# Slot weights of a loop's first pair made during its up products, two early pieces asked for ahead of the row gathers, norm rows and states loaded behind the loop

## Chip, cores and metric

One Trainium2 chip, one core. The metric is device microseconds of one launch; the time before is 1139.62 us, the median of three runs (1132.14 to 1140.8).

## What is computed

One inference step of a two-layer model over 384 tokens (128 context, 256 latent), width 1024. Layer 0 mixes with a gated linear attention, layer 1 with an mLSTM; each is followed by a mixture of experts (MoE) with 32 experts, of which a token takes two in one group. All is float32.

```python
for l in range(2):
    mod_c, mod_l = modulation(c_ctx, ...), modulation(c, ...)        # shift, scale, gate
    y = gla(h) if l == 0 else mlstm(h)                               # states in and out
    x = layernorm(ALPHA * x + mod[2] * y, ln_g[l, 0], ln_b[l, 0])
    h = x * (1 + mod[4]) + mod[3]
    # hierarchical MoE: 32 experts, comb[token, expert] has two entries other than 0
    hid = silu(h @ w_gate[e]) * (h @ w_up[e]) * comb[:, e]
    moe = sum over e of hid @ w_down[e]
    x = layernorm(ALPHA * x + mod[5] * moe, ln_g[l, 1], ln_b[l, 1])
```

## The kernel before

The program is written out by hand for the five engines; the order in the text of an engine's function is its order on the chip, and semaphores tie the engines together. Weights come in pieces of 128 x 2048 floats (1024 KB). SyncE's queue (SP) asks for them in the order of the text.

**The expert loop.** Each layer has a loop over 16 pairs of experts. An expert has three pieces: the first half of its gate and up weights (piece 0), the second half (piece 1) and the down weights (piece 2). The ring in SBUF has one slot for each of the six pieces of a pair, so a piece of pair i+1 can be asked for when that slot's piece of pair i has been used. `bring(i, u, j)` is the request for piece j of expert u of pair i. Pair 1 is an exception: both its pieces 0 and one piece 1 go to other tiles (`early_up`: the tiles zT, hT and st0), which are free at that time, so that pair 1 need not wait for pair 0's slots; pair 2 then takes those ring slots early.

TensorE (PE) runs, for each pair, `up_first` (16 products of 64 slots by 512 columns with pieces 0, L1229), `up_second` (the same with pieces 1), a turn of the hidden rows (L1238), `add_step` (adds an earlier pair's output rows to their tokens, L1253) and `down` (two halves of the output, L1246, into banks 6 and 7). Bank 6 holds the up products too, so the next pair's `up_first` waits until VectorE has read the first half of the down product (`ya_sb`).

VectorE (DVE) does, for each pair: `keep_hidden` (SiLU times up, L2370), `bring_x` for the next pair (copies the pair's slots into xs, L2335, at an offset that two register loads read, L2338), `keep_y` (mixes the two gate rows by the pair's slot weights, L2382, and multiplies the down product's halves by that, L2375: ya_sb and yb_sb), `cut_y` (splits the rows for the addition) and `pair_weights` of the next pair (L2422 to L2439: which token each slot holds, and with what weight). ScalarE (ACT) makes the SiLU (`gate`, L1775), copies the turned hidden rows (`keep_hidden`, L1779), scales one gate row by a weight's sum (`mix_gates`, L1802) and cuts rows.

**Ahead of the loop.** TensorE routes; ScalarE stores the 384 hidden rows to DRAM (h_store, three blocks, L1746), GpSimd (POOL) gathers the rows of 768 slots from there in six blocks (L633) as soon as their token numbers (`toki`) are known, TensorE turns them, and pair 0's first up product starts. Behind the gathers POOL asks for two 1 MB tables that both belong to the second norm of the layer: `gate_row` (the gates that the loop mixes) and `ln_row` (the norm's own factors). `xg_ready` tells that all slots and the routing rows are in place.

**Ahead of layer 1.** Its recurrent states (`st_ml`, 1028 KB) go to tile st0, which holds a piece of pair 1 of layer 0 until that is used; SP asks for them in the head of layer 0's loop, behind pair 2's last up piece.

Of the kernel before, what the change touches and what calls it, by code (L numbers as in the profile page):

```python
# [27 lines left out]
NT = N // P  # L28
GRID_W = 64
H = 4  # L30
DK, DV = 128, 256
MV = DV // P
# [5 lines left out]
NE = NGRP * EPG  # L38
# [5 lines left out]
NS = 2 * N  # L44
# [3 lines left out]
SC = NS // P  # L48
G = 2
# [116 lines left out]
def backbone_step(nc, A, O):  # L166
    ctx = ExitStack()
    with ctx:
# [264 lines left out]
        N_PJ_L0 = PJ_FRONT[0] + H * (PJ_HEAD + MV) - MV + 2 * NT + 2 * SC + 4  # L433
# [17 lines left out]
        def _(sp):  # L451
# [17 lines left out]
            for what in PIECES:  # L469
# [68 lines left out]

                sp.wait_ge(S["x_new"], NT * (2 * l + 1))
                for half in (S["ht_a"], S["ht_d"]):  # L540
                    sp.wait_ge(half, NT * (2 * l + 1))
                sp.wait_ge(rows_at[SC - 1], 16 * (l + 1))
                for u in range(G):
                    sp.wait_ge(landed[u][0], 16 * (g0 // G + 1))
                    sp.dma_start(early_up[u], A["w_moe"][(l * NE + G + u) * 3]).then_inc(landed[u][0], 16)
                sp.wait_ge(S["heads_done"], l + 1)
                sp.wait_ge(landed[0][1], 16 * (g0 // G + 1))
                sp.dma_start(early_up[2], A["w_moe"][(l * NE + G) * 3 + 1]).then_inc(landed[0][1], 16)
# [12 lines left out]
                if l == 0:  # L561
                    sp.dma_start(st0[:, :, :], A["st_ml"]).then_inc(S["state_in"], 16)
# [9 lines left out]
                with sp.If(n_ext > 0):  # L572
                    with sp.Fori(0, n_ext) as i:
                        e = sp.value_load(xlisti[0:1, bass.ds(i, 1)], min_val=0, max_val=NE - 1)
                        for j, freed in enumerate(("u0", "gu", "yb")):
                            sp.wait_ge(X[l][freed], i + 1)
                            sp.dma_start(ring[:, 0, X_SLOT[j], :],
                                         A["w_moe"][bass.ds((e + l * NE) * 3 + j, 1)].rearrange("a p n -> p (a n)"))\
                              .then_inc(X[l][f"l{j}"], 16)
                sp.wait_ge(used[2], g0 + NE)  # L580
# [9 lines left out]
        def _(pool):  # L590
# [20 lines left out]
            def bring_rows(x):  # L611

                pool.wait_ge(S["gate_st"], 32 * (x + 1))
                pool.dma_start(gate_row[:, :, :], gate_store[x:x + 1].broadcast_to([P, 2, D])).then_inc(S["rows_in"], 16)
                pool.dma_start(ln_row[:, :, :], A["lnrows"][x:x + 1].broadcast_to([P, 2, D])).then_inc(S["rows_in"], 16)
# [88 lines left out]
            for l in range(DEPTH):  # L704
# [15 lines left out]
                bring_rows(2 * l)  # L720
                affine(2 * l)
                gather_rows(l)
                if l == 0:
                    bring_rows(1)
# [12 lines left out]
                    pool.memset(keep[:, CH:N:P], 1.0).then_inc(S["ml_consts"], 1)  # L737
                    pool.wait_ge(S["acc_done"], 1)
# [3 lines left out]
                else:  # L742
                    bring_rows(3)
# [743 lines left out]
        def _(act):  # L1487
# [185 lines left out]
            for l in range(DEPTH):  # L1673
# [130 lines left out]
                gate(0)  # L1804
                keep_hidden(0)
                mix_gates(0)
# [41 lines left out]
        def _(dve):  # L1848
# [218 lines left out]
            for l in range(DEPTH):  # L2067
# [269 lines left out]
                def bring_x(i):  # L2337
                    off = [dve.value_load(offi[0:1, bass.ds(i * G + u, 1)], min_val=0, max_val=NS) for u in range(G)]  # L2338
# [8 lines left out]
                bring_x(0)  # L2347
# [94 lines left out]

                dve.wait_ge(S["list_row"], l + 1)
# [8 lines left out]
                dve.wait_ge(S["rows_in"], 32 * (2 * l + 2))  # L2452
                keep_hidden(0)
                bring_x(1)
                pair_weights(0)
                keep_y(0)
                cut_y(0)
                keep_hidden(1)
                bring_x(2)
                with dve.Fori(2, NPAIR - 1) as i:  # L2460
                    keep_hidden(i)
                    bring_x(i + 1)
                    keep_y(i - 1)
                    cut_y(i - 1)
# [150 lines left out]
```

## Time and profile before

| | |
|---|---|
| median of three runs | 1139.62 us (1132.14 to 1140.8) |
| profiled execution | 1142.95 us; its span 1141.2 us |
| TensorE busy | 1047.4 us (92%) |
| VectorE / ScalarE / GpSimd busy | 515.7 / 317.7 / 97.3 us |
| bytes read from HBM | 320.64 MB, mean 287 GB/s over the span |
| layer 0's loop, layer 1's loop | about 325 to 570 us, 855 to 1105 us |

Busy TensorE is counted from a product's start to its modelled end; overlapping products hide short gaps. The page averages over stages, so the stretches below are read by stage. The granted clock is the share of TensorE's full speed (2.4 GHz) that the chip allowed; 0.50 is its lower level (1.2 GHz).

### The profile page before, as it was taken

The page shows a single profiled execution, that of the slowest core. Times are in us where ns is not written, and L with a number is a line of the kernel's source. Part 1 is how long each engine was busy: PE and PEld are TensorE (multiplying, and loading weights), DVE is VectorE, ACT ScalarE, POOL GpSimd, SP SyncE. Part 2 cuts the span into 40 slices and gives each one's busy share as a digit, 9 for nine tenths or more (in the row PEclk, how much of TensorE's full clock was granted, in tenths as well). Part 3 has the DMA queues.
Part 4 walks back from the last instruction along what each step waited for, and adds up shares of the span by engine and source line. Part 5 has one row for each costly group of instructions (what it writes and reads, how often), then busy time and mean ns, then how long its engine had stood idle before and what let it go on. Part 6 is the DMA issues. An engine that isn't in the chain of part 4 may idle for free.

```text
span 1141.2 us, 13425 instructions
## 1 busy us (share of the span) xinstructions
PE 1047.4 (92%) x4516; PEld 501.1 (44%) x4516; DVE 515.7 (45%) x1188; ACT 317.7 (28%) x546; POOL 97.3 (9%) x169
## 2 busy tenths in 40 slices
PE   6999999999988999999969999999978999999995
PEld 3444534444543333333435656645553433333442
DVE  2374232336553554555674123212765345555455
ACT  1343321222431222222233334341252122221223
POOL 4000000013230000000031000000430000000000
PEclk9999999999899999999989999999969999999998
DMA  9994447493598999999852313213468899999973
GB/s 368 421 398 184 194 194 271 172 412 145 235 359 337 416 419 421 422 422 420 347 223 117 128 58 138 74 37 119 167 256 369 312 420 422 418 418 422 422 306 115
DMA packets 51305, 328.08 MB, mean 287 GB/s; under 512 B 6144, under 2 KB 8784, under 8 KB 14528
## 3 DMA queue, kind: packets, MB, share of 16 engines
q1 hardware_dynamic: 44672, 299.92, 65.3%
q0 software_dynamic: 4832, 20.68, 4.8%
q10 hardware_dynamic: 1760, 6.94, 1.6%
q8 instruction: 24, 0.39, 0.1%
q14 instruction: 17, 0.14, 0.0%
HBM read 320.64 MB, written 6.88 MB: 287 GB/s over the span
## 4 chain that ended last, share of the span: by engine, by line
PE 60%; DMA 28%; DVE 5%; issue 3%; ACT 2%; SPq 2%; POOL 0%; DVEq 0%; ACTq 0%; POOLq 0%
PE bank L768 34%; DMA ring<-in_w_moe 22%; PE bank L1229 13%; DMA ring<-in_w_mod 4%; PE bank L794 3%; PE bank L1246 2%; PE bank L1253 2%; DMA ring<-in_w_out 1%; SPq L514 1%; PE bank L1288 1%; DVE zT L1919 1%; DMA region<-h_store,toki 1%; PE bank L1206 1%; DVE lstat L1922 1%; PE bank L1297 1%
## 5 line engine op out<-in xcount | busy, mean ns | idle before, releaser
L1229 PE MATMUL bank<-ring,region 128*64 128x512 f32 x976 | 225.3, 595 | 25.9 <-DMA ring<-in_w_moe 23.2
L768 PE MATMUL bank<-ring,hT 128*128 128x512 f32 x336 | 148.1, 596 | 0.0
L1229 PEld LDWEIGHTS bank<-ring,region 128*64 128x64 f32 x976 | 73.3, 137 | 147.5 <-issue 146.4
L1246 PE MATMUL bank<-ring,region 128*64 128x512 f32 x512 | 116.5, 598 | 0.9 <-ACT region L1779 0.9
L768 PEld LDWEIGHTS bank<-ring,hT 128*128 128x128 f32 x336 | 63.0, 190 | 77.8 <-issue 76.7
L768 PE MATMUL bank<-ring,region 128*128 128x512 f32 x192 | 85.4, 597 | 4.9 <-ACT region L1737 1.6
L1789 ACT ACTIVATE hi<-region 128x512 fp32r<-128x512 f32 x60 | 37.7, 630 | 169.8 <-DVE region L2375 169.8
L768 PE MATMUL bank<-hT,ring 128*128 128x384 f32 x224 | 77.5, 499 | 1.2 <-DMA ring<-in_w_in 1.2
L2370 DVE TENSOR_TENSOR region<-region,bank 128x256 f32<-128x256 f32 x32 | 13.5, 421 | 139.9 <-ACT region L1775 139.9
L1253 PE MATMUL bank<-hi,onehot 128*128 128x512 f32 x180 | 73.9, 410 | 0.0
L1253 PE MATMUL bank<-lo,onehot 128*128 128x512 f32 x180 | 70.6, 392 | 0.0
L2375 DVE TENSOR_TENSOR region<-bank,region 128x512 f32<-128x512 f32 x60 | 41.3, 691 | 49.8 <-PE bank L1246 49.6
L1246 PEld LDWEIGHTS bank<-ring,region 128*64 128x64 f32 x512 | 34.2, 137 | 66.8 <-issue 65.1
L1802 ACT ACTIVATE region<-region 128x1024 f32<-128x1024 f32 x30 | 34.4, 1148 | 93.3 <-DVE region L2439 93.3
L768 PEld LDWEIGHTS bank<-ring,region 128*128 128x128 f32 x192 | 35.5, 190 | 47.5 <-issue 42.8
L768 PEld LDWEIGHTS bank<-hT,ring 128*128 128x128 f32 x224 | 42.4, 194 | 30.9 <-issue 5.9
L1527 ACT ACTIVATE region<-bank 128x512 f32<-128x512 f32 x24 | 14.3, 596 | 127.0 <-PE bank L768 127.0
L768 PE MATMUL bank<-region 64*128 64x256 f32 (+6 forms) x264 | 47.8, 398 | 0.8 <-DVEq L1885 0.4
L1253 PEld LDWEIGHTS bank<-hi,onehot 128*128 128x128 f32 x180 | 33.8, 188 | 30.8 <-issue 22.7
L2335 DVE COPY region<-region 128x512 f32 x67 | 25.8, 425 | 44.2 <-issue 37.7
L2382 DVE SCALAR_TENSOR_TENSOR region<-region 128x1024 f32<-128x1024 f32 x30 | 38.4, 1280 | 2.4 <-ACT region L1802 2.4
L2198 DVE TENSOR_TENSOR region<-region,bank 128x384 f32<-128x384 f32 x8 | 4.4, 554 | 77.3 <-PE bank L768 77.1
(355 smaller groups left out, 1288.9 us busy)
## 6 DMA issues: line engine op xcount, KB each, us to landing
ring<-in_w_moe SPq DMA_DIRECT2D x195, 1024.0 KB, 8.6
ring<-in_w_mod SPq DMA_DIRECT2D x42, 1024.0 KB, 11.1
ring<-in_w_in SPq DMA_DIRECT2D x21, 1024.0 KB, 8.1
region<-in_w_mod SPq DMA_DIRECT2D x5, 1024.0 KB, 13.8
ring<-in_w_out SPq DMA_DIRECT2D x4, 1024.0 KB, 7.3
ring<-in_w_out SPq DMA_DIRECT2D x8, 512.0 KB, 7.5
region<-gate_store POOLq DMA_DIRECT2D x4, 1024.0 KB, 7.7
region<-in_lnrows POOLq DMA_DIRECT2D x4, 1024.0 KB, 10.6
```

Of the source, the lines that this page charges most:

```text
L768: ins = pe.matmul(out, lhsT, rhs, start=start, stop=stop, skip_group_check=True)
L794: ins = pe.matmul(b[c * P // CT:(c + 1) * P // CT, :], scT[:, k, :], w[:, c, :], start=k == 0, stop=k == KD - 1, skip_group_check=True)
L1229: ins = pe.matmul(bank[6][u * CAP:(u + 1) * CAP, :], xs[:, k, u * CAP:(u + 1) * CAP], places[u][:, at:at + 2 * DE], start=k == 0, stop=k = ...
L1246: ins = pe.matmul(bank[6 + y][u * CAP:(u + 1) * CAP, :], turned[:, f, u * CAP:(u + 1) * CAP], w, start=f == 0, stop=f == FE - 1, skip_grou ...
L1253: return pe.matmul(bank[2 * t + y][:, :], onehot[last][:, t * P:(t + 1) * P], part[last][:, c], start=False, stop=False, skip_group_check= ...
L1527: ins = f(both[:, :, 0:DV], o[:, :].rearrange("p (a c) -> p a c", a=2), ACT.Copy)
L1789: f(hi[0][:, c], ysb[:, 1, c], ACT.Copy).then_inc(S["y_cut"], 1)
L1802: f(mixed[last], gate_row[:, 1, :], ACT.Copy, scale=wsum[last][0]).then_inc(S["gate_mix"], 1)
L2335: return dve.tensor_copy(xs[:, :, u * CAP:(u + 1) * CAP], xg[:, :, bass.ds(off, CAP)])
L2370: dve.tensor_tensor(hid, sg, bank[6][:, DE:2 * DE], ALU.mult).then_inc(S["hid_ready"], 1)
L2375: return dve.tensor_tensor(ysb[:, 1, c], b, mixed[last][:, c], ALU.mult)
L2382: dve.scalar_tensor_tensor(out=mixed[last], in0=gate_row[:, 0, :], scalar=wsum[last][1], in1=mixed[last], op0=ALU.mult, op1=ALU.add).then_ ...
```

## The change

- VectorE: in the head of a loop `pair_weights(0)` stands ahead of `keep_hidden(0)`, and waits for `xg_ready` and for the gate rows alone. The register loads of `bring_x` become a step of their own (`places_of`), ahead of `keep_hidden`, in the head and in the loop.
- ScalarE: `mix_gates(0)` stands ahead of `keep_hidden(0)`.
- SP: of the three early pieces, the one to zT (layers 0 and 1) and the one to st0 are asked for ahead of the wait for the last gathered block (`rows_at`); the one to hT stays behind it. The one to st0 waits in layer 0 for the first turned hidden rows (`PJ_ROUTE + 1`), since a late modulation piece lies in that tile; in layer 1 for the end of the heads, ahead of zT's.
- SP: the load of the states moves from the head of layer 0's loop to behind it and behind the extra experts.
- POOL: `bring_rows` is split into `bring_gates` (same place) and `bring_affine`; for the second norm of a layer the latter moves to the end of POOL's work ahead of that norm and waits for the loop's last down pieces.

```diff
 # SP
+                def into_states():
+                    sp.wait_ge(S["heads_done"], l + 1)
+                    if l == 0:
+                        sp.wait_ge(S["pj_ready"], PJ_ROUTE + 1)
+                    sp.wait_ge(landed[0][1], 16 * (g0 // G + 1))
+                    sp.dma_start(early_up[2], A["w_moe"][(l * NE + G) * 3 + 1]).then_inc(landed[0][1], 16)
+                def into_features(u):
+                    sp.wait_ge(landed[u][0], 16 * (g0 // G + 1))
+                    sp.dma_start(early_up[u], A["w_moe"][(l * NE + G + u) * 3]).then_inc(landed[u][0], 16)
+                if l == 1:
+                    into_states()
                 sp.wait_ge(S["x_new"], NT * (2 * l + 1))
                 for half in (S["ht_a"], S["ht_d"]):
                     sp.wait_ge(half, NT * (2 * l + 1))
+                into_features(0)
+                if l == 0:
+                    into_states()
                 sp.wait_ge(rows_at[SC - 1], 16 * (l + 1))
-                for u in range(G):
-                    sp.wait_ge(landed[u][0], 16 * (g0 // G + 1))
-                    sp.dma_start(early_up[u], ...).then_inc(landed[u][0], 16)
-                sp.wait_ge(S["heads_done"], l + 1)
-                sp.wait_ge(landed[0][1], 16 * (g0 // G + 1))
-                sp.dma_start(early_up[2], ...).then_inc(landed[0][1], 16)
+                into_features(1)
...
                 bring(2, 1, 1)
-                if l == 0:
-                    sp.dma_start(st0[:, :, :], A["st_ml"]).then_inc(S["state_in"], 16)
...
+                if l == 0:
+                    sp.dma_start(st0[:, :, :], A["st_ml"]).then_inc(S["state_in"], 16)
                 sp.wait_ge(used[2], g0 + NE)
 # POOL
+            def bring_affine(x):
+                if x % 2:
+                    for u in range(G):
+                        pool.wait_ge(last_down[u], 16 * (x // 2 + 1))
                 pool.dma_start(ln_row[:, :, :], ...).then_inc(S["rows_in"], 16)
 # ScalarE
                 gate(0)
+                mix_gates(0)
                 keep_hidden(0)
-                mix_gates(0)
 # VectorE
-                dve.wait_ge(S["rows_in"], 32 * (2 * l + 2))
+                dve.wait_ge(S["rows_in"], 32 * (2 * l + 1) + 16)
+                dve.wait_ge(S["xg_ready"], l + 1)
+                pair_weights(0)
                 keep_hidden(0)
-                bring_x(1)
-                pair_weights(0)
+                bring_x(1, off)
                 keep_y(0)
                 cut_y(0)
+                off = places_of(2)
                 keep_hidden(1)
-                bring_x(2)
+                bring_x(2, off)
                 with dve.Fori(2, NPAIR - 1) as i:
+                    off = places_of(i + 1)
                     keep_hidden(i)
-                    bring_x(i + 1)
+                    bring_x(i + 1, off)
```

VectorE in the head of layer 0's loop, from the end of the extra-slot lists (colx) to the mix of the gate rows, before: the hidden product reads bank6, the loads of offi are the register loads, and the rows from pcol to the last reduction are the slot weights.

```order
L2449 SCALAR_TENSOR_TENSOR colx<-bank7,colx 128x11 [waits dve_step]
L2370 TENSOR_TENSOR region<-region,bank6 128x256 [waits dve_step,sg_ready,rows_in]
L2338 TENSOR_LOAD offi
L2338 ISA x2
L2338 TENSOR_LOAD offi
L2338 ISA x2
L2335 ISA [waits gu_ready,xg_ready]
L2335 COPY region<-region 128x8x64
L2335 ISA
L2335 COPY region<-region 128x8x64
L2422 COPY pcol<-colq 128x1
L2424 SCALAR_TENSOR_TENSOR region<-region,pcol 128x384 [waits cw_step]
```

VectorE at the same place after the change:

```order
L2475 SCALAR_TENSOR_TENSOR colx<-bank7,colx 128x11 [waits dve_step]
L2447 COPY pcol<-colq 128x1 [waits dve_step,xg_ready,rows_in]
L2449 SCALAR_TENSOR_TENSOR region<-region,pcol 128x384 [waits cw_step]
L2451 SCALAR_TENSOR_TENSOR region<-region,pcol 128x384
L2454 TENSOR_TENSOR region<-region 128x384 [waits cw_step]
L2463 TENSOR_REDUCE region<-region 128x1 [waits cw_step]
L2464 TENSOR_REDUCE region<-region 128x1
L2395 TENSOR_TENSOR region<-region,bank6 128x256 [waits sg_ready]
L2358 ISA [waits gu_ready,xg_ready]
L2358 COPY region<-region 128x8x64
L2358 ISA
L2358 COPY region<-region 128x8x64
```

The slot weights moved from behind the copies to ahead of the hidden product, and the register loads left this stretch (they stand ahead of the lists now).

SP's requests ahead of layer 0's loop and in its head, before (region and ring are SBUF, in_w_moe the expert weights):

```order
L514 DMA ring<-in_w_moe 128x2048 [waits used2] x2
L545 DMA zT<-in_w_moe 128x2048 [waits rows_at5,ht_d,landed0_0,ht_a,x_new]
L545 DMA hT<-in_w_moe 128x2048 [waits landed1_0]
L548 DMA st0<-in_w_moe 128x2048 [waits landed0_1,heads_done]
L514 DMA ring<-in_w_moe 128x2048 [waits landed0_0,used0]
```

SP at the same place after the change:

```order
L515 DMA ring<-in_w_moe 128x2048 [waits used2] x2
L551 DMA zT<-in_w_moe 128x2048 [waits ht_d,landed0_0,ht_a,x_new]
L546 DMA st0<-in_w_moe 128x2048 [waits landed0_1,pj_ready,heads_done]
L551 DMA hT<-in_w_moe 128x2048 [waits landed1_0,rows_at5]
L515 DMA ring<-in_w_moe 128x2048 [waits landed0_0,used0]
```

The wait for the last gathered block (rows_at5) moved from the first of the three requests to the last, and the piece to st0 stands ahead of the one to hT.

## Rows read from the trace of the kernel before

**Rows 1.** Stages in slices, layer 0's loop; columns in the first line.

```profile
core 0: us, PE busy (x) PEld busy (x) DVE busy (x) ACT busy (x) POOL busy (x), PEclk, DMA share, GB/s
375.00:555.00 180.00, 168.72 (x748) 70.14 (x746) 92.63 (x184) 36.76 (x60) 0.00 (x0) 1.00 1.01 421
```

**Rows 2.** Chain of waits in layer 0's loop: start us, us, what.

```profile
440.25 10.41 DMA ring<-in_w_moe
```

**Rows 3.** Chain of waits, first pairs of layer 0's and of layer 1's loop.

```profile
342.85 3.06 issue
345.92 8.80 PE bank L1229 x32
...
361.67 3.58 PE bank L1229 x16
...
872.86 2.91 issue
875.77 8.80 PE bank L1229 x32
```

**Rows 4.** Timeline of PE, first pairs: start, us, instruction [idle before <-releaser].

```profile
354.63 1.99 PE L1280 MATMUL bank<-xT,alpha_i 128*128 128x512 f32 x4
357.65 3.66 PE L1229 MATMUL bank<-ring,region 128*64 128x512 f32 x16 [1.03 <-DVE region L2335]
...
361.61 3.65 PE L1229 MATMUL bank<-ring,region 128*64 128x512 f32 x16
...
887.58 3.65 PE L1229 MATMUL bank<-ring,region 128*64 128x512 f32 x16 [1.11 <-DVE region L2335]
```

**Rows 5.** Timeline of DVE, head of layer 0's loop.

```profile
334.47 0.17 DVE L2449 SCALAR_TENSOR_TENSOR colx<-bank,colx 128x11 f32<-128x11 f32 x1
...
339.20 0.91 DVE L2335 COPY region<-region 128x512 f32 x2 [1.03 <-issue]
340.03 0.15 DVE L2422 COPY pcol<-colq 128x1 f32<-128x1 f32 x1
...
342.32 0.27 DVE L2439 TENSOR_REDUCE region<-region 128x1 f32<-128x128 f32 x1
343.81 1.28 DVE L2382 SCALAR_TENSOR_TENSOR region<-region 128x1024 f32<-128x1024 f32 x1 [1.22 <-ACT region L1802]
345.13 1.29 DVE L2375 TENSOR_TENSOR region<-bank,region 128x512 f32<-128x512 f32 x2
...
356.54 0.76 DVE L2335 COPY region<-region 128x512 f32 x2 [0.96 <-issue]
```

**Rows 6.** Timeline of ACT, head of layer 0's loop.

```profile
333.33 0.49 ACT L1766 ACTIVATE region<-bank 128x384 f32<-128x384 f32 x1 [0.15 <-PE bank L768]
...
337.26 0.38 ACT L1775 ACTIVATE region<-bank 128x256 f32<-128x256 f32 x1 [2.05 <-PE bank L1229]
338.76 0.38 ACT L1779 ACTIVATE region<-bank 128x256 f32<-128x256 f32 x1 [1.12 <-PE bank L1238]
342.63 1.15 ACT L1802 ACTIVATE region<-region 128x1024 f32<-128x1024 f32 x1 [3.48 <-DVE region L2439]
```

**Rows 7.** Stages in slices, heads of both loops (columns as in rows 1).

```profile
346.00:350.00 4.00, 4.00 (x12) 1.41 (x14) 3.90 (x9) 1.08 (x2) 0.68 (x3) 0.61 1.02 365
...
354.00:358.00 4.00, 2.97 (x10) 0.91 (x8) 1.18 (x3) 1.42 (x2) 0.00 (x0) 1.00 0.56 193
...
886.00:894.00 8.00, 6.89 (x32) 2.38 (x32) 0.76 (x2) 0.40 (x2) 0.00 (x0) 1.00 0.49 170
```

**Rows 8.** Timeline of SP's queue ahead of layer 0's loop.

```profile
325.28 0.33 SPq L545 DMA_DIRECT2D zT<-in_w_moe  x1
```

**Rows 9.** DMA issues of 307 to 308 and of 354 to 355: KB, us to landing.

```profile
h_store<-region ACTq DMA_DIRECT2D x1, 512.0 KB, 4.0
...
ring<-in_w_moe SPq DMA_DIRECT2D x1, 1024.0 KB, 5.2
```

**Rows 10.** Timeline of POOL, first gather of layer 0.

```profile
312.68 1.09 POOL L633 DMA_INDIRECT region<-h_store,toki  x1 [16.46 <-DVE toki L2285]
```

## What I expect of the change

> **What bounds the kernel now.** I read the views in this order: the stages in slices, the chain of waits through a loop, then the timelines of TensorE, VectorE and ScalarE over the first pairs of each loop, then the DMA issues.
>
> Inside a loop the DMA engines are full: 180 us of layer 0's loop run at a DMA share of 1.01 and 421 GB/s [rows 1]. One piece of 1024 KB is 1.049 MB, so it costs 2.49 us there, six of them (a pair) 14.9 us. The chain shows the same: a second-half piece asked for when the half before it is used lands 10.41 us later, and TensorE waits for it [rows 2]. So a loop of 16 pairs ends when its stream of pieces ends, and TensorE's own speed inside it is no lever.
>
> The head of each loop is different. There TensorE waits three times for nothing that a transfer brings. After pair 0's down product it stands 3.06 us (layer 0) and 2.91 us (layer 1); the 32 up products of pair 1 behind that take 8.80 us in both layers, while 16 of them at full clock take 3.58 us [rows 3]; and ahead of pair 2 it waits 1.03 and 1.11 us for the slots that VectorE copies (L2335) [rows 4]. The reader should see in VectorE's rows why the first wait is there: the hidden product waits for nothing more, then two register loads (1.03 us shown as issue), the copies, the slot weights from 340.03 to 342.59, ScalarE's gate row at 342.63, VectorE's mix at 343.81, and only then, at 345.13, the first gating, which frees the bank that pair 1's first up product needs [rows 5, 6]. TensorE starts at 345.92, 0.1 us after that gating ends. The profile calls it issue, the code (`up_first(1)` waits for `ya_sb`) says which wait it is.
>
> Does an earlier TensorE reach the loop's end? Yes, if the stream follows it. The pieces of pair 2 and 3 are asked for when TensorE has used a slot, and the DMA engines do run dry in between: share 0.56 in 354 to 358 us, 0.49 in 886 to 894 us [rows 7]. A request that leaves 5 us earlier then lands 5 us earlier, and the full stream behind it starts as much sooner.
>
> **The change, part by part.**
>
> Slot weights of pair 0 ahead of its hidden product. They start when the extra-slot lists end (334.47 + 0.17 = 334.64) and the last routing row is copied (333.33 + 0.49 = 333.82), and take 340.03 to 342.59, 2.56 us: they end near 337.2. ScalarE's SiLU of pair 0 ends at 337.26 + 0.38 = 337.64, so the hidden product is not held (0.4 us to spare) [rows 5, 6]. The gate row (1.15 us) now stands ahead of the copy of the turned hidden rows, and runs from about 337.6 to 338.7; that copy started at 338.76, so it loses between nothing and 0.3 us; I take nothing [rows 6]. The wait for the routing rows that is added is over before the slot weights could start. With the register loads gone to the idle time ahead of the lists, the copies start near 338.3, the mix near 339.1, and it ends near 340.4, while the first down product is running. The 3.06 us and 2.91 us go: **-5.97**.
>
> Clock. Granted clock was 0.61 in 346 to 350 us [rows 7], that is the lower level (1.2 GHz) for most of it, right behind the idle 3.06 us. 32 products cost 8.80 instead of 2 x 3.58 = 7.16, so 1.64 us in each layer [rows 3]. Without that idle time I expect no fall: **-3.28**. If it falls all the same, this term is nothing.
>
> Register loads ahead of the hidden product of pair 1 (0.96 us of issue ahead of the copies at 356.54 [rows 5]). The copies start about 1 us sooner and TensorE's waits of 1.03 and 1.11 us [rows 4] close: **-2.14**. In the pairs after that the same loads vanish from VectorE, and it costs and brings nothing, since the pieces end every wait there.
>
> Two pieces ahead of the gathers. Before, zT's piece was asked for at 325.28 us, when the last gather had landed [rows 8]. Now zT's and st0's leave before the row gathers. By themselves they shorten nothing, because pair 1's first up product waited for the gating and not for them; they make room, so that TensorE, some 5 us ahead, still finds the ring's pieces landed. They can cost: in layer 0 st0's piece (2.49 us) leaves just as ScalarE begins to store the hidden rows (512 KB each; the one issued in 307 to 308 us took 4.0 us to land, so it ended near 311.4 [rows 9]), and the gather starts at 312.68, 0.78 us behind the row numbers that it waited for [rows 10]. From nothing (the piece passes in the gaps) to 2.0 (the writes wait for all of it, less half a us to spare); I take **+0.6**, since the writes leave part of the engines idle. In layer 1 both pieces leave far ahead, and I take nothing.
>
> The same place by a rule: in the Trainium skill's page DMA: Bandwidth & Descriptors, section Queues, rings and completion order, each DMA engine takes turns between the queues that have work, packet by packet. By that the writes would get about half of each engine until the piece is through, and the price would lie near the upper end, 2.0 instead of 0.6 (an estimate), and the total 9.4 instead of 10.8 us; it also says that a write is never shut out. The trace of before has no piece running beside these writes.
>
> Norm rows and states behind the loop. Both transfers (1 MB each; the norm rows twice) leave the head of a loop, where the DMA engines run dry anyway [rows 7], so their 2.49 us each buy nothing: 0. They are asked for again when the last down pieces have landed, far ahead of the norm that reads them, under the extra experts' products: 0, and at worst some tenths if an extra expert's piece lands later.
>
> Sum: 5.97 + 3.28 + 2.14 - 0.6 = **10.8 us**. The profiled execution took 1142.95 us (span 1141.2), so 1132.2 us on its scale. It is 3.3 us above the median of the three runs shown; on the median's scale it is 1139.62 - 10.8 = **1128.8 us**.
>
> **The rivals.**
>
> Bytes count (faster still). If the stream were already full from the gathers on, the end would move by what is taken out of it: four pieces asked for earlier and three transfers moved behind the loops, 7 x 2.49 = 17.4 us, 1122.2 us. Against it: the shares 0.56 and 0.49 [rows 7]. Chance 0.10.
>
> A new wait takes the place. Pair 2's last up piece (`bring(2, 1, 1)`) can be asked for only when pair 1's second half is done. TensorE needs it at 361.61, 6.98 us behind the start of its sums at 354.63, and without the 1.03 us wait 5.95 [rows 4]; alone it lands in 5.2 us [rows 9]. Room: 0.75 us. If two other pieces (5.0 us) are still in the queue ahead of it, it is 4.2 us late in each layer, which leaves 10.8 - 8.4 = 2.4 us: 1137.2 us. For it: TensorE gets there 5 us sooner, behind the same down pieces. Against: the early requests empty the queue. Chance 0.08.
>
> The clock falls anyway and the gather is late: 11.4 - 3.28 - 1.2 = 6.9 us, 1132.7 us. Chance 0.10.
>
> Slower: the hidden rows' stores are held by the early pieces. If the last store needed the full queue's 10.41 us instead of 4.0 [rows 2, 9], the gather would start 6.4 - 0.5 = 5.9 us late in each layer, and TensorE, idle that long, would lose 1.64 us of clock each time: 15.1 us against 11.4, so 3.7 us slower, 1143.3 us. It decides from 5.7 us a layer on. Against it: one or two pieces are 2.5 to 5 us of work. Chance 0.05.
>
> **How the numbers follow.** The forecast has 0.67; by the bounds of its own terms it saves 9.1 (gather 2.0, copy 0.3) to 11.4 us, so 1128 to 1130.5 us. About 1% (11.4 us) is what a measurement of this kernel can tell from no change, the three runs shown lying between 1132.14 and 1140.8; the forecast stands just under that line, so 0.30 of it counts as faster and 0.37 as within 1%. Faster: 0.30 + 0.10 = 0.40. Within 1%: 0.37 + 0.08 + 0.10 + 0.02 (of the slower case) = 0.57. Slower: 0.03. The range 1122 to 1137 leaves out the slower case and edges of two others.
>
> **What would show it.** Right: pair 1's first up product starts within 0.2 us of the end of pair 0's down product in both layers; granted clock 1.00 there; no wait ahead of pair 2; the first wait on a ring piece comes about 5 us sooner and the period is 14.9 us as before. Wrong: a wait on a ring piece at pair 2's second half; a gather that starts more than 2 us later against the row numbers; a DMA share at 1.0 throughout the first three pairs with pieces landing much sooner than TensorE asks for them.

## The result, and the profile after

| | before | changed |
|---|---|---|
| median of 20 runs each | 1143.46 us | 1135.96 us |
| ratio, 95% interval | | 0.9941 (0.9923 to 0.9959) |
| profiled execution, its span | 1142.95, 1141.2 us | 1136.24, 1134.5 us |

The change saves 0.59%, 6.7 us of 1143.46 (4.7 to 8.8 by the interval), where 10.8 were forecast. Part of the distance between 1128.8 and 1135.96 is the reference: the forecast started from a median of three runs, 1139.62, and 20 runs have 1143.46. The gain itself is what has to be explained.

The head of each loop does what the prediction said. The chain of waits after (start us, us, what), to be read beside [rows 3], layer 0 above and layer 1 below:

```profile
340.69 3.65 PE bank L1269 x16
344.34 6.87 PE bank L1252 x32
...
357.13 3.58 PE bank L1252 x16
...
375.35 12.41 DMA ring<-in_w_moe
...
866.76 3.65 PE bank L1269 x16
870.41 6.87 PE bank L1252 x32
```

The first down product (L1269 now) is followed at once by pair 1's up products, with no issue between them, and 32 of those take 6.87 us instead of 8.80. TensorE's timeline after, where [rows 4] had waits of 1.03 and 1.11 us:

```profile
353.11 3.65 PE L1252 MATMUL bank<-ring,region 128*64 128x512 f32 x16
...
357.06 3.65 PE L1252 MATMUL bank<-ring,region 128*64 128x512 f32 x16
...
879.27 3.65 PE L1252 MATMUL bank<-ring,region 128*64 128x512 f32 x16
```

VectorE's timeline after, layer 0, to [rows 5]: the lists' last row, the last of the slot weights, the hidden product, the copies, the mix and the first gating.

```profile
336.03 0.17 DVE L2475 SCALAR_TENSOR_TENSOR colx<-bank,colx 128x11 f32<-128x11 f32 x1
...
338.72 0.28 DVE L2464 TENSOR_REDUCE region<-region 128x1 f32<-128x128 f32 x1
339.24 0.42 DVE L2395 TENSOR_TENSOR region<-region,bank 128x256 f32<-128x256 f32 x1 [0.24 <-ACT region L1798]
339.57 0.76 DVE L2358 COPY region<-region 128x512 f32 x2
340.27 1.28 DVE L2407 SCALAR_TENSOR_TENSOR region<-region 128x1024 f32<-128x1024 f32 x1
...
342.74 0.69 DVE L2400 TENSOR_TENSOR region<-bank,region 128x512 f32<-128x512 f32 x1 [1.18 <-PE bank L1269]
```

The slot weights end at 339.00 and ScalarE's SiLU at 339.20, so the hidden product waits for the SiLU as it did before; the gating now waits for the down product (L1269) and not for the mix. The granted clock of the stretch where [rows 7] had 0.61 (columns as in [rows 1]), and that of the gap behind it:

```profile
346.00:350.00 4.00, 4.00 (x22) 1.32 (x20) 2.93 (x7) 0.00 (x0) 0.00 (x0) 1.00 0.95 389
354.00:358.00 4.00, 4.00 (x22) 1.43 (x20) 0.00 (x0) 0.38 (x1) 0.00 (x0) 1.00 0.42 152
```

Part of what was given back stands ahead of the loop. DMA issues from 300 to 316 us (KB each, median us to landing), first before, then after:

```profile
h_store<-region ACTq DMA_DIRECT2D x3, 512.0 KB, 2.9
```

```profile
h_store<-region ACTq DMA_DIRECT2D x3, 512.0 KB, 6.9
...
st<-in_w_moe SPq DMA_DIRECT2D x1, 1024.0 KB, 8.8
```

The three stores of the hidden rows take 6.9 us instead of 2.9. GpSimd's timeline after shows who waits for them, the first gather and the slow one, to [rows 10]; VectorE's below it has the first row numbers and its 128x1536 product:

```profile
312.96 1.07 POOL L653 DMA_INDIRECT region<-h_store,toki  x1 [16.16 <-DVE toki L2308]
...
318.28 2.04 POOL L653 DMA_INDIRECT region<-h_store,toki  x1 [0.30 <-issue]
```

```profile
309.38 0.15 DVE L2308 CAST toki<-tokf 128x1 int32<-128x1 f32 x1
...
317.75 1.76 DVE L2348 TENSOR_TENSOR region<-ident,qw 128x1536 f32<-128x1536 f32 x1
```

The row numbers were there at 309.53 and the gather started at 312.96, 3.43 us later; before it was 0.83, from the end of this row of VectorE's timeline to the gather of [rows 10]:

```profile
311.70 0.15 DVE L2285 CAST toki<-tokf 128x1 int32<-128x1 f32 x1
```

The profile after names VectorE as the gather's releaser, but that had long been done: it was the last store, which was asked for at 304.70 and landed 7.99 us later, at 312.69. Where the two profiled executions part, in us from one start to the next, by TensorE's, VectorE's and GpSimd's timelines:

| stretch | layer 0 before, after | layer 1 before, after |
|---|---|---|
| row numbers to first gather | 0.83, 3.43 | 0.77, 0.77 |
| first gather to pair 0 | 12.57, 13.85 | 13.34, 13.25 |
| pair 0 to pair 2 (the head) | 32.40, 26.30 | 32.32, 26.38 |
| pair 2 to second half of pair 5 | 48.43, 49.68 | 48.59, 49.76 |
| from there to second half of pair 15 | 149.07, 149.59 | 149.48, 149.42 |
| first extra product to the norm's first turn | 13.40, 13.91 | 25.14, 25.64 |

The head gains 6.10 + 5.94 = 12.0 us. The first row gives back 2.6, the stretch behind pair 2 gives back 1.25 + 1.17, the loop of layer 0 another 0.5, and the last row 0.5 in each layer. The 1.28 us of the second row and 2.7 us that the changed execution had gained before the routing go with TensorE's granted clock: in 294 to 303 us it was 0.53 before and 0.88 after, in 315 to 323 us 0.79 before and 0.50 after. Whether the late gather, for which TensorE stood idle, brought the second of these falls is not shown. The experiments have to say which of these belong to the change.

### The profile page after: what moved, and what is told of

Its sections match the earlier page's. It is cut to its first block, busy times and chain, and to the rows that moved or that the text cites. A ratio compares the mean times of both kernels' runs of the same rounds, so it can differ in the third digit from the quotient of the medians.

```text
span 1134.5 us, 13416 instructions
## 1 busy us (share of the span) xinstructions
PE 1044.1 (92%) x4516; PEld 499.4 (44%) x4516; DVE 513.1 (45%) x1188; ACT 317.4 (28%) x546; POOL 98.7 (9%) x169
## 4 chain that ended last, share of the span: by engine, by line
PE 55%; DMA 28%; DVE 7%; ACT 5%; issue 2%; SPq 1%; POOL 0%; PEld 0%; ACTq 0%; PEldq 0%; DVEq 0%
PE bank L791 34%; DMA ring<-in_w_moe 24%; PE bank L1252 13%; PE bank L817 2%; PE bank L1269 1%; DMA ring<-in_w_out 1%; SPq L515 1%; DMA region<-h_store,toki 1%; DVE zT L1942 1%; DMA ring<-in_w_mod 1%; PE bank L833 1%; DVE lstat L1945 1%; DVE region L2070 1%; DVE region L2064 1%; PE bank L1229 1%
## 5 line engine op out<-in xcount | busy, mean ns | idle before, releaser
L1269 PE MATMUL bank<-ring,region 128*64 128x512 f32 x512 | 116.5, 598 | 1.7 <-ACT region L1802 0.9
L1269 PEld LDWEIGHTS bank<-ring,region 128*64 128x64 f32 x512 | 34.6, 137 | 67.3 <-issue 65.8
L791 PEld LDWEIGHTS bank<-ring,region 128*128 128x128 f32 x192 | 35.5, 190 | 47.6 <-issue 42.8
L2430 DVE TENSOR_TENSOR lo<-region,hi 128x512 fp32r<-128x512 f32 x60 | 38.6, 684 | 0.0
```

The source lines that it names most:

```text
L791: ins = pe.matmul(out, lhsT, rhs, start=start, stop=stop, skip_group_check=True)
L1269: ins = pe.matmul(bank[6 + y][u * CAP:(u + 1) * CAP, :], turned[:, f, u * CAP:(u + 1) * CAP], w, start=f == 0, stop=f == FE - 1, skip_grou ...
L2430: ins = dve.tensor_tensor(lo[0][:, c], ysb[:, 1, c], hi[0][:, c], ALU.subtract)
```

## The experiments

Ratios are to the kernel before on the same chip, and differences between runs are differences of these ratios. Theory A in the first five: the order on VectorE and ScalarE is worth 6 us a layer, and the moved transfers take part of it back; the later runs each state their own. "Late" is the time from the end of the first row numbers' cast to the first gather.

**The order alone**, on the kernel before:

```
 gate(0)                      dve: pair_weights(0)
+mix_gates(0)                      keep_hidden(0)
 keep_hidden(0)                    bring_x(1, off)   # off loaded ahead
-mix_gates(0)                      (SP, POOL as before)
```

> The kernel before with the change's order on VectorE and ScalarE alone (slot weights and gate row ahead of pair 0's hidden product, register loads ahead of the waits); no transfer is moved. Theory A (the early pieces beside the stores of the hidden rows gave part of the gain back): pair 1's first up product starts with no stall in both layers and TensorE's head gains about 6 us in each, the stores land in 2.6 to 4.0 us as before, the last gather in layer 0 is not late; what the full stream gives back at its start (1.2 us a layer, if it is the same) stays: 2 x 4.7 = 9.4 us faster than before, some 1134 us where before is 1143.5, so 2 to 3 us faster than the whole change. Rival B (the early pieces are what lets TensorE run: without them pair 1's up pieces land too late): the waits on the pieces of pair 1 or pair 2 come in place of the stall, 3 to 4 us a layer, and the gain is under 4 us, 1140 or more.

Measured 0.9935 (0.9912 to 0.9958), as fast as the whole change, where theory A had 2 to 3 us less than that. The stores take 2.8 us (median) and the gather is 0.83 and 0.77 us late, as theory A has it. But rival B is there too, in part: TensorE's timeline has two waits on pieces in layer 0,

```profile
349.58 0.61 PE L1229 MATMUL bank<-st,region 128*64 128x512 f32 x1 [1.09 <-DMA ring<-in_w_moe]
...
360.15 3.65 PE L1229 MATMUL bank<-ring,region 128*64 128x512 f32 x16 [1.00 <-DMA ring<-in_w_moe]
```

the first in the head, which takes 27.85 us and not 26.30 (layer 1: 26.70 for 26.38), the second behind it, at pair 2's second half. The early pieces do keep pair 1 and 2 fed, and lose about as much elsewhere.

**The moved transfers alone**: the changed kernel with `gate`, `keep_hidden`, `mix_gates` and VectorE's loop in the order of before.

> The changed kernel with the order on VectorE and ScalarE put back as before; the moved transfers stay. Theory A: the stall of 2.9 to 3.1 us behind pair 0's down product and the slower up products behind it are back in both layers, the last gather in layer 0 comes 2.6 to 3.9 us late against the routing, each layer's extra experts lose 0.5 us: 3 to 5 us slower than before, 1147 us where before is 1143.5. Rival B (the moved transfers cost nothing and only the order counts): as before, 1143.5. Rival C (the bytes taken out of the head count): 5 us or more faster than before.

Measured 1.0046 (1.0021 to 1.0070), 5.3 us slower than before. TensorE's stalls are back,

```profile
348.01 1.09 PE L1252 MATMUL bank<-zT,region 128*64 128x512 f32 x1 [3.06 <-issue]
...
880.36 1.02 PE L1252 MATMUL bank<-zT,region 128*64 128x512 f32 x1 [2.91 <-issue]
```

and the gather is 3.97 us late in layer 0 and 2.67 in layer 1, as theory A has it. With these transfers in place the order is worth 1.0046 - 0.9941 = 0.0105, 12.0 us: what the head gains in the table.

**The states' piece behind the gathers**, in layer 0:

```
 into_features(0)
-if l == 0: into_states()
 sp.wait_ge(rows_at[SC - 1], 16 * (l + 1))
 into_features(1)
+if l == 0: into_states()
```

> The changed kernel, but in layer 0 the piece for the states' tile is asked for behind the last gather again, as before; the other early piece and all else stay. Theory A (that piece holds the stores of the hidden rows): the three stores land in 2.6 to 4.0 us instead of 6.9 to 8.0, the gathers start within 1 us of the row numbers, the last gather and pair 0's first up product come 2.5 to 4 us sooner; pair 1's second half needs the piece some 18 us behind pair 0's first up product, so it is not late. 2.5 to 4 us faster than the whole change, 1132 to 1133.5 where that is 1136. Rival B (the stores are slow for another reason, such as the piece asked for 4 us earlier or other rows of the same stretch): stores still at 6 us or more and the same time within 1 us. Rival C (it lands too late for pair 1): a wait on it takes the gain back, 1136 or more.

Measured 0.9915 (0.9886 to 0.9943), 3 us faster than the change by the ratios, though the intervals overlap. The rows are clear: the issues of 300 to 316 us, then GpSimd's and VectorE's timeline,

```profile
h_store<-region ACTq DMA_DIRECT2D x3, 512.0 KB, 2.9
```

```profile
313.28 1.10 POOL L653 DMA_INDIRECT region<-h_store,toki  x1 [16.41 <-DVE toki L2308]
```

```profile
312.30 0.15 DVE L2308 CAST toki<-tokf 128x1 int32<-128x1 f32 x1
```

0.83 us late again, and no wait for the piece in pair 1: its head is 26.31 us. Rival C falls.

**Norm rows and states in the head again**, on the changed kernel (their requests and the wait on `rows_in` as before):

> The changed kernel with the norm rows and the states asked for in the head of the loop again, as before. Theory A (behind the loop they run beside the extra experts' pieces and cost about half a us in each layer; in the head they fill time in which the DMA engines idle): 0.5 to 1 us faster than the whole change, 1135 to 1135.5 where that is 1136; no wait on a piece ahead of the extra experts' products. Theory A does not say what the start of the full stream loses; if the states' transfer there keeps the engines together, it loses less than 1.2 us in layer 0. Rival B (the bytes in the head count): two transfers of 2.49 us come back into layer 0's stream, up to 5 us slower than the whole change, 1141.

Measured 0.9942 (0.9918 to 0.9966), the same as the change. The last stretch of the table is 13.41 and 25.15 us, as before the change, so moving them costs 0.5 us a layer in this stretch. In the changed kernel it is a wait of TensorE for the extra expert's pieces: the norm rows, asked for at 562.73 on GpSimd's queue, landed at 567.81, and layer 0's three pieces, asked for from 564.22 on, took 7.1, 9.0 and 8.7 us, in this run 5.0, 6.9 and 6.0. The waits in the changed kernel:

```profile
577.95 1.94 PE L1320 MATMUL bank<-ring,region 128*64 128x512 f32 x8 [0.77 <-DMA ring<-in_w_moe]
...
1100.27 1.95 PE L1311 MATMUL bank<-ring,region 128*64 128x256 f32 x16 [0.27 <-DMA ring<-in_w_moe]
```

The total did not show it; in the profiled execution the gathers were 4.80 and 2.23 us late. Rival B, up to 5 us slower, does not show either.

**Both undone**:

> The changed kernel with two edits undone: in layer 0 the states' tile is filled behind the last gather again (as in e3_states_late), and the norm rows and states are asked for in the head of the loop again (as in e4_tail_back). Theory A (the two prices are separate: 3.4 us before pair 0 of layer 0, and about 0.5 us ahead of each layer's extra experts): 23.5 us from the first turn of hidden rows to pair 0's first up product in layer 0 (26.9 in the whole change), 13.4 us from the extra experts' first product to the next layer's first turn (13.9), no wait ahead of the extras' down products, and 0.5 to 1 us faster than e3_states_late: ratio to before 0.990 to 0.991, 1132.5 us. Rival B (the norm rows asked for behind the gathers and the states in the stream put their 5 us back into layer 0): up to 3 us slower than e3_states_late, 1136.

Measured 0.9935 (0.9909 to 0.9961): the rows of theory A (13.41 and 25.15 us at the end, the gathers 0.83 and 0.77 us late), but no gain over the states' piece alone: 0.9935 is 2.3 us above its 0.9915, with overlapping intervals, where theory A had 0.5 to 1 us less and rival B up to 3 us more. From row numbers to pair 0 it took 15.2 us and not the 14.1 of the states' run; in 315 to 323 us TensorE's granted clock was 0.50 here and 0.79 there, which I had not put in. From pair 2 to pair 15's second half layer 0 took 199.7 us, in the states' run 197.6, so a price of the moved transfers in the head is not excluded.

**Stores asked for first**:

```
-sp.wait_ge(S["pj_ready"], PJ_ROUTE + 1)
+sp.wait_ge(S["pj_free"], PJ_ROUTE + 2 * NT)
```

> The changed kernel with one number changed: in layer 0 the piece for the states' tile is asked for when ScalarE has copied the last hidden row, so the stores of the hidden rows are asked for ahead of it by nothing to 3 us instead of 1 to 4 us behind it. Theory A (each DMA engine works off what was asked for first, and in the change no packet of a store moved for 3.8 us after its request, until the two pieces ahead were nearly through): the stores move at once, land in 2.6 to 4.5 us, the piece lands behind them, and the gathers start within 1 us of the row numbers: 23.5 to 24 us from the first turn of hidden rows to pair 0's first up product instead of 26.9, as fast as e3_states_late within 1 us, 1133.5. Rival B (the engines take turns between the two queues whatever was asked for first): the last store shares with the piece and lands 1.3 us or more later than in e3_states_late, 25 us or more to pair 0, 1135 or more. Rival C (the gathers, now beside the piece, are slower instead): stores quick, but the first gathers land 2 us later and pair 0 with them.

Measured 0.9965 (0.9941 to 0.9989). Theory A of this run fell in part: the first two stores took 4.7 us each, but the third, asked for at 304.28, 0.03 us ahead of the piece, took 8.8 (the issues of 304 to 304.5 us, the piece's and the store's),

```profile
st<-in_w_moe SPq DMA_DIRECT2D x1, 1024.0 KB, 8.9
h_store<-region ACTq DMA_DIRECT2D x1, 512.0 KB, 8.8
```

and the gather was 4.18 us late, which is nearer to rival B, a last store that shares with the piece. The queues' packets, MB and share in 306 to 311 us of this kernel (q1 is SP's queue, q10 ScalarE's):

```profile
q1 hardware_dynamic: 132, 0.99, 52.2%
q10 hardware_dynamic: 147, 0.54, 29.8%
```

and in the changed kernel, in 301.69 to 305.45 us, from the first store's request on:

```profile
q1 hardware_dynamic: 145, 1.06, 101.9%
...
q10 hardware_dynamic: 1, 0.00, 0.3%
```

Where piece and store were asked for together, the queues moved about as many packets each from 306 us on, 132 and 147, and as the store's are 4 KB and the piece's 8 KB, the store got a third of the bytes. Where pieces had been asked for earlier, one packet of a store moved in 3.76 us. The other way round it was the same: in 304.31 to 306 us of this kernel, while the first two stores, asked for earlier, ran out, ScalarE's queue moved 177 packets and the piece's queue 2. So theory A's order of request held between older and newer requests, and turns between two of the same moment. The rule that the Trainium skill gives in DMA: Bandwidth & Descriptors (section Queues, rings and completion order), that an engine takes turns between queues packet by packet, agrees with the first pair of lines (132 to 147), if the profile's packets are the page's, and not with the second (145 to 1). Why a request does not begin to take turns while older ones are in the other queue, no run here settles.

**VectorE's product behind pair 0's copies** (the four lines of `diag` moved behind `bring_x(0, ...)`):

> The changed kernel with VectorE's product of the identity and the routing rows (128x1536, 1.76 us) put behind the copies of pair 0's slots, so that it no longer runs while GpSimd issues the gathers. Theory A (GpSimd's gather issue stands while that product runs: 2.04 us for the one gather issued beside it, 0.94 to 0.96 for the others, in each of four runs where they overlapped): all gathers in layer 0 are issued in 0.94 to 1.14 us each, the last gather is issued 1.0 to 1.1 us sooner against the first one (6.6 us behind it, where the change has 7.7), and pair 0 starts 1 us sooner against the stores; 1 us faster than the change, 1135. The stores are as late as in the change. Rival B (that gather was slow because the DMA queue was busy): one gather issue of 2 us again.

Measured 0.9967 (0.9936 to 0.9998). All six gathers of layer 0 are issued in 0.94 to 1.07 us, the fifth, the slow one of the change, among them:

```profile
318.75 0.94 POOL L653 DMA_INDIRECT region<-h_store,toki  x1 [0.30 <-issue]
```

So the 2.04 us were the product beside it. Overlap alone does not do it: in the other runs each gather whose issue began while the product ran took 1.35 to 2.41 us and ended 0.8 us behind the product's end, while a gather during which the product began took 0.94 or 0.95 us with up to 0.94 us of overlap, and the product its 1.76 to 1.78. In the Trainium skill, SBUF — State Buffer (section SBUF: two separate sides), VectorE's two-input products and GpSimd share a port that whichever starts first holds for a whole instruction; the rows agree where the product started first, 2.04 against 0.94 us, and show no hold-up of a product that started second. But pair 0 does not come 1 us sooner: from first gather to pair 0 it takes 13.43 us against 13.85, and the slow gather is one that pair 0 does not read. That part of the expectation missed, and so did the time: it is 3 us above the change's ratio, not 1 below, with overlapping intervals and the gathers 4.02 and 2.29 us late.

**Register loads behind the hidden product again** (`places_of` called inside `bring_x`):

> The changed kernel with VectorE's two register loads put back behind the hidden product, in all pairs; slot weights and moved transfers stay. Theory A (the loads stood ahead of the copies of pair 1's and pair 2's slots): TensorE waits about 1 us for those copies ahead of pair 2 in both layers, and the mix of pair 0's gate comes 1 us later, which the first down product still covers (it ends 0.2 us or more behind the gating): head 27.4 us instead of 26.3 from pair 0's first up product to pair 2's, 2 us slower than the change, 1138. Rival B (the full stream gives the end anyway and takes it in): the same time, 1136.

Measured 0.9977 (0.9951 to 1.0003). TensorE's waits ahead of pair 2 are back,

```profile
354.16 3.65 PE L1252 MATMUL bank<-ring,region 128*64 128x512 f32 x16 [1.04 <-DVE region L2358]
...
879.92 3.65 PE L1252 MATMUL bank<-ring,region 128*64 128x512 f32 x16 [1.12 <-DVE region L2358]
```

and the heads take 27.35 and 27.42 us, 1.05 and 1.04 more. The time is 0.0036 or 4 us above the change, in the direction of theory A; the intervals overlap, so the time alone tells neither its 2 us nor rival B's none.

**One early piece in each layer**: layer 0 as in the states' run, and in layer 1 zT's piece behind the gathers.

```
-into_features(0)
-if l == 0: into_states()
+if l == 0: into_features(0)
 sp.wait_ge(rows_at[SC - 1], 16 * (l + 1))
+if l == 1: into_features(0)
 into_features(1)
+if l == 0: into_states()
```

> The changed kernel with one early piece left in each layer: in layer 0 the states' tile, in layer 1 the piece for zT, is filled behind the last gather again. Theory A (what an early piece costs is the stores of the hidden rows that it holds: 2.6 to 4.0 us late in layer 0 in six runs, and 1.2 to 1.9 us late in layer 1 in five runs of eight, where zT's piece is the last one ahead of the stores): in both layers the first gather is issued 0.77 to 0.83 us behind the first row numbers, the stores land in 4.5 us or less, the head from pair 0 to pair 2 stays at 26.3 to 26.7 us, and the kernel is 4 to 5 us faster than the whole change: ratio to before 0.990, 1131.5 us where before is 1142.5. Rival B (in layer 1 the piece is needed before the gathers): TensorE waits for zT's piece ahead of pair 1 and layer 1's head is 28 us or more. Rival C (layer 1's lateness is hidden): as e3_states_late, ratio 0.9915.

Measured 0.9903 (0.9874 to 0.9932), 1132.88 us, the lowest ratio of all: clearly faster than before, and 4 us below the change's ratio, with intervals that just overlap. VectorE's row numbers and GpSimd's first gather, layer 0 and layer 1:

```profile
311.90 0.15 DVE L2311 CAST toki<-tokf 128x1 int32<-128x1 f32 x1
...
837.36 0.15 DVE L2311 CAST toki<-tokf 128x1 int32<-128x1 f32 x1
```

```profile
312.88 1.09 POOL L656 DMA_INDIRECT region<-h_store,toki  x1 [12.04 <-DMA h_store<-region]
...
838.28 1.12 POOL L656 DMA_INDIRECT region<-h_store,toki  x1 [11.63 <-DVE toki L2311]
```

0.83 and 0.77 us late; the heads are 26.30 and 26.38 us. One number of the expectation missed: the stores still took 4.4 to 5.5 us, beside the one early piece, and the routing covers that.

**The same with norm rows and states in the head**:

> As f1_one_early, and the norm rows and the states are asked for in the head of the loop again. Theory A: the head and the gathers as in f1_one_early, and 0.2 to 0.6 us less from each layer's first extra product to the norm behind it (13.4 and 25.15 us instead of 13.6 to 13.9 and 25.2 to 25.8): 0.5 to 1 us faster than f1_one_early. Rival B (their 5 us of transfers in layer 0's head count): slower than f1_one_early by 1 us or more.

Measured 0.9918 (0.9887 to 0.9950), not to be told from the last run, though 1.7 us above it where theory A had 0.5 to 1 below and rival B 1 or more above. Its last stretches are 13.41 and 25.14 us, against 13.41 and 25.39. In three pairs of runs (the change, the states' run and one early piece, each with and without norm rows and states in the head) putting these back cost 0.1, 2.3 and 1.7 us by the ratios, each within the intervals: the 0.5 us behind the loop is seen, a gain in the total is not.

**Layer 1's piece alone**:

> The changed kernel with the piece for zT asked for behind the last gather in layer 1 alone; layer 0 as changed. Theory A: layer 1's stores land in 4.5 us or less and its first gather is 0.77 us behind the row numbers (0.77 to 2.7 us in the runs with the early piece); layer 0's stores stay at 7 to 8 us and its first gather 3.4 to 4.8 us behind. In the mean 1 us faster than the change, 1135, which the rounds can't tell; the rows can. Rival B: layer 1's gather still late, for another reason.

Measured 0.9932 (0.9909 to 0.9954). Layer 0's gather is 3.53 us late, layer 1's 0.77, as theory A has it; layer 1's stores took 5.1 to 5.9 us, more than I allowed.

**The changed kernel again**:

> The changed kernel once more, one look. In its profiled execution the two layers lost 1.2 us each between pair 2 and the full stream (49.7 us from pair 2's to pair 5's second half, 47.8 to 49.9 us over all kernels), and layer 1's gather was not late, in contrast to five other kernels with the same transfers. Theory A (both are chance of the execution: which engine of the stream is behind, and where TensorE's clock falls ahead of the stores): 48 to 50 us in each layer, not the same in both, and a gather in layer 1 that is 0.8 to 2.7 us behind its row numbers. Rival B (the loss belongs to the changed kernel): 49.7 us in both layers again.

This one execution took 1140.58 us. From pair 2 to the full stream (pair 5's second half) it took 48.33 and 48.93 us, against 49.68 and 49.76 in the first execution and 48.43 and 48.59 before: most of that loss was of the execution, not of the change. Layer 1's gather this time was 2.63 us late, by VectorE's and GpSimd's timelines:

```profile
840.31 0.15 DVE L2308 CAST toki<-tokf 128x1 int32<-128x1 f32 x1
```

```profile
843.10 1.03 POOL L653 DMA_INDIRECT region<-h_store,toki  x1 [13.50 <-DMA h_store<-region]
```

The other runs with both early pieces in layer 1 say which it will be. In the six late ones zT's piece was asked for 1.3 to 1.9 us ahead of the first store, and in the 10 us ahead of that store TensorE's granted clock was 0.88 to 0.94; in the three that were not late, the change's own profile among them, it was 3.9 to 5.2 us and 0.50 to 0.59. That fits stores which come sooner behind the piece where TensorE is faster. In the change's profile the last store landed 0.20 us behind the row numbers, so the 0 us of that execution were luck.

## Why the prediction was wrong, and where it was right

**The head: right.** From the first down product to pair 1 TensorE took 6.72 and 6.56 us, now 3.48 in both layers: 6.3 us for the 5.97 of the stalls. From pair 1 to pair 2 it took 11.73 and 11.81, now 8.94 and 9.02: 5.6 us for the 3.28 of the clock and 2.14 of the register loads, and the run with the loads put back measured their part as 1.05 + 1.04. All three together, with what pair 0 gained, are 12.0 us for 11.4. The clock did not fall there (1.00), so that rival's clock term is out; its 6.9 us stand near the measured 6.7 by coincidence, since the 3.28 us that it gave up were gained and other terms cost instead. Wherever the order was in and no piece was late, in eight kernels besides, the heads took 26.3 to 26.7 us.

**The gather: the step that failed.** The sum took 0.6 us off for layer 0, out of 0 to 2.0, and nothing for layer 1. Against the 0.83 us of before, the gather was 2.6 us later in the profiled execution, and 3.0 in the mean of the seven executions that have layer 0's two pieces as the change has them (late by 3.39 to 4.80). (The prediction reads 0.78 us between row numbers and gather before; the rows give 0.83.) In layer 1 it was 0 in the profiled one, 1.9 when the changed kernel ran again, and 1.1 in the mean of the nine executions with both pieces early (0.77 to 2.67 against 0.77). I had counted the one piece that leaves beside the stores by its own 2.49 us. It is not alone: zT's piece, asked for at 296.87, still stood ahead of it, and one packet of a store moved in 3.76 us. The range's upper end was too low for that reason, and the price near it, 2.0, that I had read out of the rule on turns was nearer than mine but still short; that a write is never shut out did not show in those 3.76 us. For layer 1 the words "leave far ahead" were wrong: zT's piece left at 826.19 and the first store at 830.09, behind a queue that was still full.

**Norm rows and states: mis-sized.** "0, and at worst some tenths", for the reason named there: the sum had 0, and it is 0.5 us in each layer of the change's profile, 0.2 to 0.7 in 12 of the 16 layers of the eight other executions that have them there (0, 0, 0.1 and 1.2 in the rest), and nothing in the kernels that don't. That putting them back gains this much in the total is not shown.

**The stream follows TensorE: held up, with a spread.** In the profiled execution 4.53 us of advance at pair 2 were 3.28 in the full stream, with a piece that landed in 12.41 us; over all kernels that stretch takes 47.6 to 49.9 us, whatever the transfers, and the changed kernel itself had 48.3 and 48.9 the second time. What sets it in one execution is open, and so is whether the moved norm rows and states lengthen or shorten it.

Head 12.0, less 3.0 and 1.1 for the gathers and 1.0 behind the loops, is 6.9 us; 6.7 were measured. That this comes so near is partly luck: it takes means for the gathers and one profile for the rest, and nothing for the stretches behind pair 2 and for the clock, which differ by 2 us and more between executions. Of the rivals, bytes that count and a new wait at pair 2 did not show; the slower case, stores held by the early pieces, was the right mechanism with too high a price: it took 2.6 to 4.0 us in layer 0 and 0 to 1.9 in layer 1, not 5.9 in each layer with a fall of the clock behind it.

## What to carry to other kernels

A request that leaves early is not free where it meets a small transfer on which a chain waits: look at what else is still in the queue at that moment, not only at the request itself. Look at more than one execution, since whether a transfer meets another can differ between them: the same two pieces cost 0 or 1.9 us in layer 1, with 3.90 or 1.91 us from zT's request to the first store. An early piece pays only for the wait that it removes; here one in each layer removed what two did (heads of 26.30 and 26.38 us either way), and the second one held the stores.

## What was not expected of the hardware

One packet of a store moved in 3.76 us while two pieces were ahead in the other queue, but 147 packets against 132 when both were asked for at once, and 2 packets of a piece against 177 of stores that had been asked for before it. A gather is issued in 0.94 to 1.24 us, and in 1.35 to 2.41 us where it begins while VectorE's 1.76 us product runs; it then ends 0.8 us behind the product. TensorE's half-clock stretches around the routing moved between executions of one kernel: 0.88 in 294 to 303 us in one and 0.50 in the other.
